# Opening of a hybrid decoder trunk: idle turns of the identity, an early table load, and the split of x reordered between VectorE and ScalarE

**Profiler page.** One profiled execution on the slowest core, in us unless ns is written; L12 is line 12 of the kernel. 1 busy time (PEld: TensorE's weight loads), 2 busy tenths in 40 slices (PEclk: granted clock), 3 DMA queues, 4 the chain that ended last, 5 costly groups with the idle time before them and its releaser, 6 DMA issues.

```text
span 572.6 us, 8894 instructions
## 1 busy us (share of the span) xinstructions
PE 547.0 (96%) x3327; PEld 409.8 (72%) x3327; DVE 395.9 (69%) x652; ACT 291.9 (51%) x584; POOL 43.7 (8%) x86
## 2 busy tenths in 40 slices
PE   4999999998999999999999999999899999999994
PEld 3777867777877766676887687777787777667763
DVE  4776996686866786765656679668877667676542
ACT  3647545623565554452543673562456545455431
POOL 3001100220000000000340110013000000000000
PEclk9999999998999999999999999999999999999998
DMA  9648465365111110111423756627321122000112
GB/s 260 180 146 215 114 160 107 88 135 138 38 38 38 38 37 1 38 38 38 109 76 94 182 133 164 129 62 148 98 68 38 40 73 73 1 1 2 38 37 74
DMA packets 92042, 49.94 MB, mean 87 GB/s; under 512 B 40912, under 2 KB 90208, under 8 KB 92000
## 3 DMA queue, kind: packets, MB, share of 16 engines
q1 hardware_dynamic: 89376, 45.17, 31.0%
q0 software_dynamic: 1536, 3.15, 2.3%
q10 hardware_dynamic: 1088, 1.06, 0.6%
HBM read 44.12 MB, written 2.10 MB: 81 GB/s over the span
## 4 chain that ended last, share of the span: by engine, by line
PE 80%; DVE 10%; issue 4%; ACT 3%; DMA 2%; POOL 0%; POOLq 0%; DVEq 0%; ACTq 0%
PE z_ps L1444 13%; PE z_ps L1446 12%; PE z_ps L1445 12%; PE s_ps L1516 7%; PE t_ps L1538 7%; PE o_ps L1574 5%; PE a_ps L1574 4%; PE o_ps L1444 3%; PE o_ps L1446 3%; PE o_ps L1445 3%; DVE w_lo L1072 2%; PE s_ps L1522 2%; PE t_ps L1543 1%; PE t_ps L1548 1%; PE t_ps L1635 1%
## 5 line engine op out<-in xcount | busy, mean ns | idle before, releaser
L1444 PE MATMUL z_ps<-h_hi,w_hi 128*128 128x512 f32 x248 | 102.1, 412 | 3.1 <-DVE h_lo L1056 2.3
L1008 ACT ACTIVATE probs<-s_ps,mn 128x128 f32<-128x128 f32 (+3 forms) x128 | 66.6, 523 | 74.6 <-DVE mn L1346 72.9
L1446 PE MATMUL z_ps<-h_hi,w_lo 128*128 128x512 f32 x248 | 97.8, 394 | 0.0
L1445 PE MATMUL z_ps<-h_lo,w_hi 128*128 128x512 f32 x248 | 97.8, 394 | 0.0
L866 ACT ACTIVATE w_hi<-stage 128x1024 fp32r<-128x1024 f32 x56 | 58.9, 1054 | 60.2 <-PE z_ps L1446 36.5
L1346 DVE TENSOR_REDUCE mn<-s_ps 128x1 f32<-128x384 f32 (+3 forms) x88 | 52.4, 637 | 50.2 <-PE s_ps L1522 50.0
L1072 DVE TENSOR_TENSOR w_lo<-stage,w_hi 128x1024 fp32r<-128x1024 f32 x56 | 68.4, 1221 | 10.6 <-ACT w_hi L866 9.8
L1444 PEld LDWEIGHTS z_ps<-h_hi,w_hi 128*128 128x128 f32 x248 | 47.3, 191 | 16.5 <-issue 6.6
L1446 PEld LDWEIGHTS z_ps<-h_hi,w_lo 128*128 128x128 f32 x248 | 47.1, 190 | 10.4
L1445 PEld LDWEIGHTS z_ps<-h_lo,w_hi 128*128 128x128 f32 x248 | 47.3, 191 | 8.7 <-issue 0.2
L1516 PE MATMUL s_ps<-k_st,q_st 64*128 64x128 f32 (+3 forms) x384 | 46.7, 356 | 0.2
(11 more groups left out here) (228 smaller groups left out, 915.3 us busy)
## 6 DMA issues: line engine op xcount, KB each, us to landing
stage<-in_w_in SPq DMA_DIRECT2D x28, 512.0 KB, 4.2
stage<-in_w_in SPq DMA_DIRECT2D x32, 256.0 KB, 3.8
stage<-in_cmp_k_w SPq DMA_DIRECT2D x8, 512.0 KB, 3.8
stage<-in_cmp_v_w SPq DMA_DIRECT2D x8, 512.0 KB, 5.0
stage<-in_w_out SPq DMA_DIRECT2D x8, 512.0 KB, 3.5
stage<-in_w_out SPq DMA_DIRECT2D x16, 256.0 KB, 3.9
swp<-E POOLq DMA_DIRECT2D x48, 64.0 KB, 2.3
out<-xT SPq DMA_DIRECT2D x8, 256.0 KB, 2.8
```

Source lines behind the costliest of these rows:

```text
L1008: act.activation(probs[:, 4 * pair + 2 * g + r, c0:c0 + W], s_ps[g][:, at * W:(at + 1) * W], ACT.Exp, scale=-1.0, bias=mn[:, m % 2, g, at: ...
L1444: pe.matmul(bank, w_hi[:, slot, at:at + P], x_hi, start=first, stop=False)
L1445: pe.matmul(bank, w_hi[:, slot, at:at + P], x_lo, start=False, stop=False)
L1446: ins = pe.matmul(bank, w_lo[:, slot, at:at + P], x_hi, start=False, stop=last)
```

**Timings so far.**

- time of 3 runs: 574.74 us (573.56 to 575.91)
- profiled execution: its own time, its span: 574.41 us, 572.6 us
- busy share PE, DVE, ACT, POOL: 96%, 69%, 51%, 8%
- chain that ended last: PE 80%, DVE 10%, issue 4%, ACT 3%, DMA 2%
- w_hi of a weight chunk (ACT, 128x1024), mean: 1054 ns
- w_lo of a weight chunk (DVE, 128x1024), mean: 1221 ns

**Computes.**

```python
def rmsnorm(x, g):
    xf = x.astype(F32)
    y = xf * lax.rsqrt(jnp.mean(xf * xf, axis=-1, keepdims=True) + EPS)
    return (y * g.astype(F32)).astype(x.dtype)
...
def hybrid_layer(x, g, w_in, ...):
    h = rmsnorm(x, g)
    z = h @ w_in          # columns u, gates, q, kc, vc, ks, vs, ...
    ...                   # RG-LRU on u; compressed, selected and window attention on q, k, v
    return x + y @ w_out
...
for l in range(DEPTH):
    h = hybrid_layer(h, ...)
return rmsnorm(h, final_g)
```

**Change tried.**

- TensorE turns the identity 20 times into a bank that is not read, between the wait for the first constants and the wait for the norm scales.
- ScalarE runs one Copy on a 128x1 column as soon as the first constants are there, after its DMA issues.
- Tiles 3, 5 and 7 of x are copied from PSUM by ScalarE instead of VectorE, with a semaphore of their own.
- VectorE makes the low part of tile m-1 right behind its copy of tile m; the weight splits move (second chunk: ScalarE behind tile 4, VectorE behind low part 4; third chunk: VectorE ahead of the mean of squares).
- ScalarE's four sums of squares come behind the last high part, two ahead of the third chunk's w_hi and two behind it.

```diff
@@ -53,7 +53,7 @@
 
 FIRST_PIECES = (5, 6)
 ROUND_PIECES = ((3,) * 9 + (2,) + (1,) * 5 + (2,) * 8 + (1,), (4,) * 9 + (3,) + (2,) * 5 + (3,) * 8 + (1,))
-X_AHEAD = 3
+X_AHEAD, X_ON_ACT, N_WARM = 3, (3, 5, 7), 20
 FIRST, SECOND, LAST = "kc", "vc", "vw"
 GROUPS = [(0, 0), (0, 2), (0, 1), (1, 0), (1, 1), (1, 2), (2, 0), (2, 2), (2, 1), (3, 2), (3, 0), (3, 1)]
 
@@ -489,7 +489,7 @@
         nsp, psp = sb("nsp", [P, 8]), sb("psp", [P, 8])
         hba, hbi = sb("hba", [P, 8]), sb("hbi", [P, 8])
         ms, mhalf, rt = sb("ms", [P, TT]), sb("mhalf", [P, TT]), sb("rt", [P, TT])
-        x_sq = sb("x_sq", [P, TT])
+        x_sq, table = sb("x_sq", [P, TT]), sb("table", [P, 1])
 
 
         par_row, pos_row = E[:, 0, 0:P], E[:, 0, P:2 * P]
@@ -514,7 +514,7 @@
 
         x_in = [sem(f"x_in{c}") for c in range(TT)]
         norm_in, par_in, tab_in, small_in = sem("norm_in"), sem("par_in"), sem("tab_in"), sem("small_in")
-        x_turned, x_copied, x_squared, x_mean = sem("x_turned"), sem("x_copied"), sem("x_squared"), sem("x_mean")
+        x_turned, x_copied, x_copied_act, x_squared, x_mean = sem("x_turned"), sem("x_copied"), sem("x_copied_act"), sem("x_squared"), sem("x_mean")
         staged = [sem(f"staged{k}") for k in range(N_STAGE)]
         stored = sem("stored")
 
@@ -549,6 +549,14 @@
 
         z_free, a_free = {"dve": z_dve, "out": x_new, "fin": fin_read}, {"dve": a_dve, "act": a_act}
         N_CONST = 7
+
+        def wait_x(eng, m):
+
+            on_act = sum(k in X_ON_ACT for k in range(m + 1))
+            if m in X_ON_ACT:
+                eng.wait_ge(x_copied_act, on_act)
+            else:
+                eng.wait_ge(x_copied, m + 1 - on_act)
 
         def wait_z(eng, key):
 
@@ -885,20 +893,30 @@
             act.dma_start(par_row[PG:PG + DEPTH * KT, :], norm_g.rearrange("l (m p) -> (l m) p", p=P)).then_inc(norm_in, 16)
             x_part(act, 1)
             x_part(act, 3)
+            act.wait_ge(first_consts, 1)
+            act.activation(table[:, :], ones[:, 0:1], ACT.Copy)
             act.wait_ge(a_dve, 1)
+
+            def x_squares(t):
+
+                act.activation(dump[t].rearrange("p a n -> p (a n)"), x_tok[:, t, :], ACT.Square,
+                               accum_out=x_sq[:, t:t + 1]).then_inc(x_squared, 1)
+
             for m in range(KT):
-                act.wait_ge(x_copied, m + 1)
+                if m in X_ON_ACT:
+                    act.wait_ge(x_turned, m + 1)
+                    act.activation(xT[:, m, :], x_banks[m % X_AHEAD][:, :], ACT.Copy).then_inc(x_copied_act, 1)
+                wait_x(act, m)
                 act.activation(h_hi[:, m, :], xT[:, m, :], ACT.Copy, scale=par[:, PG + m:PG + m + 1]).then_inc(h_hi_ok, 1)
-                if m in (1, 5):
+                if m in (1, 4):
                     split_hi(m // 4)
-                if m == 6:
-                    for c in range(TT):
-                        act.wait_ge(x_in[c], 16)
-                if m >= 6:
-                    for t in (2 * m - 12, 2 * m - 11):
-                        act.activation(dump[t].rearrange("p a n -> p (a n)"), x_tok[:, t, :], ACT.Square,
-                                       accum_out=x_sq[:, t:t + 1]).then_inc(x_squared, 1)
+            for c in range(TT):
+                act.wait_ge(x_in[c], 16)
+            x_squares(0)
+            x_squares(1)
             split_hi(2)
+            x_squares(2)
+            x_squares(3)
             split = N_RING
             for st in sched:
                 kind = st[0]
@@ -1159,20 +1177,16 @@
             dve.tensor_copy(par[:, 0:DEPTH * KT], aux_bank("norm")[:, 0:DEPTH * KT]).then_inc(a_dve, 1)
             dve.wait_ge(a_dve, 1)
             x_copy(0)
-            x_copy(1)
-            x_copy(2)
-            split_lo(0)
-            h_low(-1, 0)
-            for m in range(3, KT):
-                h_low(-1, m - 2)
-                x_copy(m)
-                if m == 6:
-                    split_lo(1)
-            h_low(-1, KT - 2)
+            for m in range(1, KT):
+                if m not in X_ON_ACT:
+                    x_copy(m)
+                h_low(-1, m - 1)
+                if m in (1, 5):
+                    split_lo(m // 4)
             h_low(-1, KT - 1)
+            split_lo(2)
             dve.wait_ge(x_squared, TT)
             dve.tensor_scalar(ms[:, :], x_sq[:, :], 1.0 / D_MODEL, EPS, ALU.mult, ALU.add).then_inc(x_mean, 1)
-            split_lo(2)
             diagonal(-1)
             dve.wait_ge(a_full, aux_no["params"] + 1)
             dve.tensor_copy(par[:, DEPTH * KT:NPAR], aux_bank("params")[:, DEPTH * KT:NPAR]).then_inc(a_dve, 1)
@@ -1582,7 +1596,7 @@
                 if m % 2 == 0:
                     pe.wait_ge(x_in[m // 2], 16)
                 if m >= X_AHEAD:
-                    pe.wait_ge(x_copied, m - X_AHEAD + 1)
+                    wait_x(pe, m - X_AHEAD)
                 for t in range(TT):
                     ins = pe.transpose(x_banks[m % X_AHEAD][:, t * P:(t + 1) * P], x_tok[:, t, m * P:(m + 1) * P], ident[:, :])
                 ins.then_inc(x_turned, 1)
@@ -1597,6 +1611,8 @@
 
             n_norm = DEPTH * KT
             pe.wait_ge(first_consts, 1)
+            for _ in range(N_WARM):
+                pe.transpose(o_ps[:, 0:P], ident[:, :], ident[:, :])
             pe.wait_ge(norm_in, 16)
             pe.transpose(aux_bank("norm")[:, 0:n_norm], par_row[0:n_norm, :], ident[0:n_norm, 0:n_norm]).then_inc(a_full, 1)
```

**Forecast.** The opening was taken as bound by waits for x, table load, copies, high and low parts, everything behind by TensorE. About 2.8 us earlier in the opening gave 574.7 - 2.8 = 571.9 us, 8 in 10 between 570.2 and 573.7.

**Outcome.** New time over old: 0.9947, so faster.

The kernel takes 572.18 us (median of 16 runs, 570.0 to 573.93) against 574.82 us of the kernel before (16 runs, 573.56 to 577.89): 2.64 us less, ratio 0.9947, 95% interval 0.9934 to 0.9961. The profiled execution took 573.22 us, 1.19 us less than that of before.

The account below looks back on a forecast made before the run.

Parts of the forecast that it names:

- The mechanism: Opening: waits run from x to the first product at 12.55 us, then products wait for copies, high and low parts until 20.55.
- the 1.28 us table load leaves the chain: Opening, ScalarE: the load runs while x is under way; first high part at 7.35 us instead of 8.20.
- the ladder of copies, high and low parts gets about 3 us shorter: Opening, VectorE and ScalarE: sixth low part ready at about 18.4 us; its product starts the unbroken run at 21.48 before.
- the sums of squares end about 1 us ahead of their use: Opening, ScalarE: moved behind the last high parts, the sums still end about 1 us before the product needing them.
- TensorE does not set the pace in the opening: Opening: products wait for VectorE and ScalarE; only from 20.55 us on is TensorE without gaps.
- the turned tiles run fast behind the idle turns: Opening, TensorE: x's turns begin later than before but run faster after the twenty idle turns.
- the idle turns delay x by 1.1 us: Opening, TensorE: idle turns from 1.78 us last about 4.2 us, so x and the norm scales begin some 1.1 us later.
- nearly all of the gain of the opening reaches the end: Behind the opening: everything is bound by TensorE and moves along, so nearly all of about 2.8 us reaches the end.
- The fear that idle turns and ScalarE's copies out of PSUM (over 1 us each) would eat the gain: Opening: idle turns at 0.28 us each and slow copies lose the ladder about 3 us, giving 574.8 us; no separate chance given.

**Why the prediction was right, and what in it was not.**

The forecast was 571.9 us, 2.8 us less than before, and 572.18 us was measured, 2.64 us less (ratio 0.9947, interval 0.9934 to 0.9961). **The main cause of the gain is the new order of copies, low parts, splits and sums of squares, with the table load taken off the path: with these two alone and no idle turns the kernel took 571.91 us against 576.24 on one chip (ratio 0.9925) and 571.69 against 575.10 on another (0.9939). The order alone gave 0.9956 (0.9938 to 0.9974), the table load alone 0.9982 (0.9965 to 0.9999); the twenty idle turns added nothing that could be measured.** In a profile without the turns the first product starts 1.85 us earlier than before (10.70 against 12.55), a wait of 0.88 us for the low part of the second weight chunk is gone, and the sixth piece of `kc`, the sixth of the eight products of the first weight chunk, comes 3.09 us earlier (18.39 against 21.48). Which part of the new order brings how much was not tested.

The mechanism was right for the first product and wrong behind it. The forecast had the products wait for the low parts of x until 20.55 us; in the kernel before TensorE waited there for 0.88 us in all, and with the change not at all. That 2.64 us came out so near 2.8 is in part luck: of two profiled executions of the change one gained 0.51 us at the sixth piece and the other 2.84.

Point by point. The first profile of the change is an execution of 573.22 us, the second one of 573.59 us; "without turns" is the change less its twenty idle turns, an execution of 572.48 us. A turn is a 128x128 transpose on TensorE; the ladder is the row of copy, high part and low part of each tile of x.

| step | forecast | change, first profile | second profile | without turns |
|---|---|---|---|---|
| first turn of x, us | 6.0 | 6.52 | 5.67 | 4.94 |
| first high part, us | 7.35 | 8.54 | 7.23 | 6.96 |
| first product (before: 12.55), us | 11.0 | 12.18 | 10.88 | 10.70 |
| sixth piece of kc (before: 21.48), us | 18.4 | 20.97 | 18.64 | 18.39 |

- That the 1.28 us table load leaves the chain: it held. In every kernel with the early load it runs from about 2.5 to 3.8 us, while x is still on its way, and the first high part follows the first copy directly. Alone it is worth about 1 us over the runs, barely clear of noise, and nothing in its one profile: with the old order VectorE copies the third tile ahead of the first low part of the weights (w_lo), and that tile's x landed at 9.1 us there, so the waiting only changed its cause and the first product came at 12.93 us, 0.38 later than before. Together with the new order it is worth more at the head: without turns the first product starts at 10.7 us, with the table load put back as well at 11.87 us. The Trainium skill ("ScalarE: Activation LUTs", "What ACT_TABLE_LOAD costs") gives about 1283 ns for the load, which the traces confirm, and about 1380 ns of draining besides for every switch to a different set. At the first load of this kernel no such time shows: in the kernel before, the load took 6.91 to 8.19 us and the next activation started at 8.20.
- That the ladder of copies, high and low parts gets about 3 us shorter: it held in two of the three profiles. Each copy by ScalarE took 0.58 us, against 0.68 on VectorE. The sixth low part began at 20.32 us before, at 17.39 without turns, at 17.07 in the second profile of the change, but at 19.09 in the first. For the ladder is not free of TensorE, which turns tiles four to eight of x between its products; in the first profile it did so at the lower clock until 17.8 us. That the sums of squares end about 1 us ahead of their use held too: 1.3 us without turns, 1.7 and 2.0 with them.
- That TensorE does not set the pace in the opening, and that the turned tiles run fast behind the idle turns: the first failed, the second held in one profile (four turns of x in 0.60 us) and not for the first tile in the other (1.06 us). For the kernel before, the first holds only up to the first product: from 12.55 to 20.55 us TensorE waits once, 0.88 us for the second w_lo, and is busy otherwise. With the change it does not wait again after its first product, in both profiles, and the first products meet the lower clock: the clock that the turns had brought fell again in the wait between the turned tiles and the first product (9.5 to 12.15 us in the first profile) or two matmuls behind it (11.5 us in the second). In the first profile the matmuls added 0.43 us each until 17.6 us, and only 0.51 us of the gain was left at the sixth piece; in the second profile, where the clock rose 3 us earlier and was back at 15 us, 2.84 us were left. The forecast took one path for all executions; there are several, and the sum of 2.8 us fits the better of the two that were seen, though there TensorE, and not the sixth low part (ready at 17.8 us), set the time of the sixth piece.
- That the idle turns delay x by 1.1 us: about right, 1.6 us in the first profile (the turns took 4.53 us) and 0.8 us in the second (3.74 us). The forecast charged them with this and counted on fast turns of x behind them, but not on a clock that falls again. On one chip the change took 573.02 us and the change without turns 571.69 us; the intervals of their ratios (0.9944 to 0.9974, 0.9920 to 0.9958) overlap, so the net price of the turns, 1.3 us by the medians, stays open. The turns alone in the kernel before gave 0.9986 (0.9971 to 1.0002), no clear change either.
- That nearly all of the gain of the opening reaches the end: shown up to 139 us, and hidden behind it. By equal instructions of the traces, 0.27 of 0.51 us was left there in the first profile, 2.56 of 2.84 in the second, 2.64 of 3.09 without turns. What comes on top in the first pair of profiles is not the opening's: behind a wait of 2.14 us for ScalarE, the same in both kernels, the clock fell to 0.5 for about 7 us in the profile of before and not in that of after, which moved them 2.6 us further apart. Behind that same wait it fell in seven of the eight profiles of this study, so the one without it is the exception. Between 556 and 561 us the clock fell for 3.4 us in four of the eight, both profiles of the change among them, at 1.5 to 1.6 us each. The runs of one kernel differ in the same way: of the 16 of the change, the five with the lowest mean granted clock (0.984 to 0.988) took 572.79 to 573.93 us, the four with the highest (0.993 and 0.994) 570.00 to 571.75.
- The fear that idle turns and ScalarE's copies out of PSUM (over 1 us each) would eat the gain: the copies took 0.58 us, and the turns 0.19 to 0.23 us each.

**What to carry to other kernels.**

Before an engine is warmed for a stretch, look whether it will be busy up to that stretch: here the turns were followed by waits of 1.4 to 2.65 us, the clock that they had brought fell again in both profiles, and x was still delayed by 0.8 to 1.6 us. Whether idle turns in that last wait itself would have kept the clock was not tried. Work on the order of the helpers first (who copies, what stands ahead of the first operand, where a table load falls), since that gain (3.1 us at the sixth product of the first chunk) stood in both profiles of the change without its turns. Check in the rows how long the engine that is said to wait does wait: here TensorE waited 0.88 us in the 8 us for which the products were said to wait. A single pair of profiles can differ by 2 us from clock changes elsewhere; follow equal instructions through both traces, and read where their distance changes, before a difference in time is put down to an edit.

**What the runs showed of the hardware that was not expected.**

- The place where the clock rises is not fixed to the kernel. In two profiles of the same change the first tile's four turns, behind the same twenty idle ones, took 1.06 and 0.60 us; the clock rose at 7.6 us in one and at 4.6 us in the other. The Trainium skill ("TensorE: Matmul & The Clock Gate", Part 1) says that the watch over the engine's activity "doesn't reset when your kernel starts", so that the place of the change varies from run to run. These two traces agree that it varies, but by 3.0 us, where the page gives about half a microsecond.
- A wait of TensorE of 2.14 us in the middle of dense work was followed by a clock of 0.5 in seven of eight profiles, and by none in the eighth.
- x's second column block landed between 8.3 and 9.1 us in these profiles, although it is issued at 1.28 us; with the table load and the order mended, the third tile's turn, which waits for it, is what the chain of the kernel without turns starts from.
